# A hybrid RG-LRU and sparse-attention block on 8 cores: the input given feature-major and unnormalised, 1/rms applied late, tanh in place of sigmoid, merged pairs in the recurrent branch

## What was changed

- The host gives x a second time, as `x_feat`, feature-major (2048 features on partitions by 512 tokens), in four loads of 1 MB. `u_hi` and `u_lo` are made from it with the gain alone, without 1/rms, and the 64 transposes are gone. The first weight unit is rounded and split in four pieces between the features.
- Token-major x (4 MB) is still loaded, after the third unit's load, for the sums of squares. 1/rms goes into a row over all partitions by one matmul against ones (`scale_row`), and into a column of the own tokens (`rs_own`); it is applied where `rx`, the index scores, the attention scores, `v` and the own-token projections leave PSUM.
- Sigmoid is written as tanh of half the argument, with the factors 0.5 and the added 1 folded into later operations. In the recurrent branch both halves of a pair go through one instruction, the scan included; the mask on the input is replaced by zeros in the decay at eight places.
- In STEPS three `rx` units follow the first unit, own-token units are fewer at the beginning, `k` 0 and `k` 1 come during the last two pairs, and index steps stand at other places.

The diff, cut to its core:

```diff
     unit("ik")
-    do(("ik_out", 0))
-    for c in range(2):
-        unit("rx", c)
-        do(("rx_out", c))
-        some(3)
-    do(("split", 0))
+    unit("rx", 0)
+    do(("ik_out", 0), ("softplus",), *(("x_sum", t) for t in range(TT)), ("x_scale",))
+    do(("scale_turn",))
+    unit("rx", 1)
+    do(("scale_out",), ("rx_out", 0), ("conv", 0))
+    unit("rx", 2)
+    do(("rx_out", 1), ("conv", 1))
     some(2)
+    do(("rx_out", 2), ("split", 0))
+    some(2)
...
+        if n <= 2:
+            return (3, 3, 5)[n]
         return min(len(UNITS), max(n + LEAD_FEW, min(n + LEAD_MANY, FEW_FROM)))
...
         sp.dma_start(consts[:], dram["consts"]).then_inc(const_in, 16)
-        for t in range(TT):
-            sp.dma_start(xt[:, t], dram["x"][P * t:P * t + P, :]).then_inc(x_in[t], 16)
         for n, (kind, i, part) in enumerate(UNITS):
+            if n == 0:
+                sp.dma_start(x_feat[:, 0:4], dram["x_feat"][0].rearrange("p (c n) -> p c n", c=4)).then_inc(feat_in[0], 16)
+            if n == 1:
+                for q in range(1, 4):
+                    sp.dma_start(x_feat[:, 4 * q:4 * q + 4], dram["x_feat"][q].rearrange("p (c n) -> p c n", c=4)).then_inc(feat_in[q], 16)
+            if n == 3:
+                for t in range(TT):
+                    sp.dma_start(xt[:, t], dram["x"][P * t:P * t + P, :]).then_inc(x_in[t], 16)
...
-            A.activation(junk[:], xt[:, t], ACT.Square, accum_out=ss1[:, t:t + 1]).then_inc(x_sq, 1)
...
-            A.activation(u_hi[:, f], bank[1 + f % 7][:], ACT.Copy, scale=par(PR_GMIX, f)).then_inc(feat_hi, 1)
+        for q in range(4):
+            act.wait_ge(feat_in[q], 16)
+            for f in range(4 * q, 4 * q + 4):
+                A.activation(u_hi[:, f], x_feat[:, f], ACT.Copy, scale=par(PR_GMIX, f)).then_inc(feat_hi, 1)
+            if q == 0:
+                act.wait_ge(raw_in[RAW_PLACE[0][0]], 16)
+            A.copy(w_hi[HI_PLACE[0][0]][:, PIECES[q]], raw[RAW_PLACE[0][0]][:, PIECES[q]]).then_inc(first_hi, 1)
...
+        def x_sum(t):
+            act.wait_ge(x_in[t], 16)
+            A.activation(xt[:, t], xt[:, t], ACT.Square, accum_out=ss1[:, t:t + 1]).then_inc(x_sq, 1)
...
-                    A.activation(dst[:, j], bank[b][:], ACT.Sigmoid, bias=par(row, c)).then_inc(drained[b], 1)
+                    A.activation(dst[:, j], bank[b][:], ACT.Tanh, scale=0.5,
+                                 bias=half_bias[:, KR * gate + c:KR * gate + c + 1]).then_inc(drained[b], 1)
...
         def lru_scan(p):
-            for j in range(2):
-                act.wait_ge(lru_var, 2 * p + j + 1)
-                A.activation(rr[:, j], th[:, j], ACT.Sqrt).then_inc(lru_mult, 1)
+            act.wait_ge(lru_var, p + 1)
+            A.activation(rr[:], th[:], ACT.Sqrt, scale=0.25).then_inc(lru_mult, 1)
...
+            V.tensor_tensor(rx[:, c % 2], bank[b][:], scale_row, ALU.mult).then_inc(drained[b], 1)
...
-                V.tensor_tensor_scan(th[:, j], aa[:, j], ii[:, j], 0.0, ALU.mult, ALU.add).then_inc(lru_h, 1)
+            flat = [t[:].rearrange("p j n -> p (j n)") for t in (th, aa, ii)]
+            V.tensor_tensor_scan(*flat, 0.0, ALU.mult, ALU.add).then_inc(lru_h, 1)
...
-            for t in range(TT):
-                feature(f, t)
-            first_unit(f - 7)
...
                 for k in range(KD):
+                    if n == 0:
+                        pe.wait_ge(first_lo, k // 4 + 1)
+                        pe.wait_ge(feat_lo, k + 1)
                     ins = three(dst[:], wh[:, k], wl[:, k], u_hi[:, k], u_lo[:, k], k == 0, k == KD - 1)
+                    if n == 2 and k == 9:
+                        scale_turn()
...
+        def scale_turn():
+            dst = free(("scale_row",))
+            pe.wait_ge(ones_ok, 1)
+            pe.wait_ge(x_spread, TT)
+            T.matmul(dst[:], ones[:], spread[:].rearrange("p t n -> p (t n)"), start=True, stop=True).then_inc(misc_done, 1)
```

More of the change, by code:

```diff
@@ L94, in blocks @@
         return [(kind, i, part) for kind, n in kinds for i in range(n) for part in range(PARTS.get(kind, 1))]
-    own = blocks((("rg", 1), ("iq", 1))) + [("iq", 1, 0), ("iq", 1, 1), ("iq", 1, 2), ("iw", 0, 0), ("iq", 1, 3)]
-    own += [("rg", 1, part) for part in range(4)]
+    own = blocks((("rg", 1), ("iq", 1))) + [("rg", 1, 0), ("rg", 1, 1), ("iw", 0, 0), ("rg", 1, 2), ("rg", 1, 3)]
+    own += [("iq", 1, part) for part in range(4)]
     own += blocks((("q", 2), ("ga", 4), ("gb", 4), ("br", 4)))
@@ L102, in some, with some_index @@
             unit(*own.pop(0))
+    index = [("index", c) for c in range(KR)]
+    def some_index(n=0):
+        some(1)
+        do(*(index.pop(0) for _ in range(n)))
     unit("ik")
-    do(("ik_out", 0))
-    for c in range(2):
-        unit("rx", c)
-        do(("rx_out", c))
-        some(3)
-    do(("split", 0))
+    unit("rx", 0)
[3 more added lines that the diff above has]
+    do(("scale_out",), ("rx_out", 0), ("conv", 0))
@@ L112, in make_steps @@
+    unit("rx", 2)
+    do(("rx_out", 1), ("conv", 1))
     some(2)
-    index = [("index", c) for c in range(KR)] + [("index_sum",)]
+    do(("rx_out", 2), ("split", 0))
+    some(2)
     for p in range(KR // 2):
[L116 to L122, removed]
+        take = iter(((0, 0, 0, 0, 0), (0, 0, 0, 1, 1), (1, 1, 0, 0, 0), (2, 1, 1, 0, 0))[p])
@@ L140, in make_steps @@
-        some_index()
-    do(("lru_out", KR // 2 - 1))
+        some_index(next(take))
+        do(("gated", p), ("decay", p))
+        if p < 3:
+            do(("conv", 2 * p + 2))
+        do(("variance", p))
+        unit(*(("rx", 2 * p + 3) if p < 3 else ("k", 1)))
+        some_index(next(take))
+        do(("lru_scan", p))
+        some_index(next(take))
+        if p < 3:
+            do(("rx_out", 2 * p + 3), ("conv", 2 * p + 3))
+        do(("lru_out", p))
+        if p < 3:
+            unit(*(("rx", 2 * p + 4) if p < 2 else ("k", 0)))
+            some_index(next(take))
+            if p < 2:
+                do(("rx_out", 2 * p + 4))
+            do(("split", p + 1))
+            some_index(next(take))
@@ L158, in make_steps @@
     for hd in range(1, HEADS):
[L159 to L162, removed]
+        if hd > 1:
+            unit("k", hd)
+            do(("k_out", hd))
         for steps_beside in beside[hd]:
@@ L258, in place_banks, with take @@
     place, rank, uses, turn_of, ranks = {}, {}, [0] * 8, {}, {"turn": 0, "misc": 0}
-    def take(pool, banks, key):
+    def take(pool, banks, key, ranked=True):
         b = banks[turn_of.get(pool, 0) % len(banks)]
@@ L264, in take @@
         uses[b] += 1
-        if pool in ranks:
+        if pool in ranks and ranked:
             rank[key] = ranks[pool]
@@ L279, in place_banks @@
                     for gate in range(2):
-                        if c % 2 == 0 or gate == 0:
-                            take("misc", misc, ("gate", c, gate))
+                        if c % 2 == 0 or gate == 0 or c == KR - 1:
+                            take("misc", misc, ("gate", c, gate), c % 2 == 0 or gate == 0)
                         else:
@@ L293, in place_banks @@
             take("turn", turning, st)
+        elif st[0] == "scale_turn":
+            take("misc", misc, ("scale_row",))
+            take("misc", misc, ("scale_own",))
         elif st[0] in ("index", "scores", "pt", "pv", "turn_ctx"):
@@ L310, in build @@
     given("x", (S, D))
+    given("x_feat", (4, P, UNIT))
     given("consts", (P, CONSTS))
@@ L329, in build @@
     u_lo = at("u_lo", 36, [P, KD, S], F32R)
+    x_feat = at("x_feat_sb", 36, [P, KD, S])
     raw = [at(f"raw{r}", kb, [P, UNIT]) for r, (kb, _after, _until) in enumerate(RAW_PLACES)]
@@ L387, in build @@
     x_in = [sem(f"x_in{t}") for t in range(TT)]
+    feat_in = [sem(f"feat_in{q}") for q in range(4)]
     raw_in = [sem(f"raw_in{r}") for r in range(len(RAW_PLACES))]
@@ L527, in ik_out, with softplus, x_scale, scale_out @@
             act.wait_ge(unit_done, LAST_UNIT["ik", 0] + 1)
-            act.wait_ge(feat_t, KD)
             A.copy(ik_hi[:], bank[b][:]).then_inc(ik_rounded, 1)
-        def rx_out(c):
-            b, _use = PLACE["rx", c]
-            act.wait_ge(unit_done, LAST_UNIT["rx", c] + 1)
-            if c >= 2:
[L536 to L540, removed]
+        def softplus():
+            act.wait_ge(sp_step, 2)
+            A.activation(sp_t[:, 1], sp_t[:, 0], ACT.Exp, scale=-1.0).then_inc(sp_exp, 1)
+        def x_sum(t):
+            act.wait_ge(x_in[t], 16)
+            A.activation(xt[:, t], xt[:, t], ACT.Square, accum_out=ss1[:, t:t + 1]).then_inc(x_sq, 1)
+        def x_scale():
+            act.wait_ge(x_sq, TT)
+            A.activation(ss1, ss1, ACT.Sqrt, bias=eps, scale=1.0 / D).then_inc(x_root, 1)
+        def scale_out():
+            b, _use = PLACE["scale_own",]
+            misc_ready(act, ("scale_own",))
+            A.copy(rs_own, bank[b][:, 0:1]).then_inc(drained[b], 1)
+        def conv(c):
+            b, use = PLACE["rx", c]
+            act.wait_ge(drained[b], use + 1)
```

(119 more changed lines are left out.)

196 lines of the change are left out of this document (61 added, 135 removed).

## The program it belongs to

```python
u = rms_norm(h, norm_mix_g)            # h * rsqrt(mean(h*h) + eps) * g
rx, rgate, q, k, v, iq, ik, iw, gate_a, gate_b = split(u @ w_in)
xc = causal_depthwise_conv(rx, conv_w, conv_b)
# rg_lru(xc)
r = sigmoid(block_diag_linear(xc, w_r, b_r)); i = sigmoid(block_diag_linear(xc, w_i, b_i))
log_a = -8.0 * r * softplus(-lam)
a = exp(log_a); h_t = a * h_(t-1) + sqrt(-expm1(2 * log_a)) * i * xc
ya = h_t * gelu(rgate)
yb = dsa_sparse_attention(q, k, v, iq, ik, iw, slopes)   # index scores, top 128 keys, softmax
mixed = sigmoid(gate_a) * (ya @ w_branch_rnn) + sigmoid(gate_b) * (yb @ w_branch_attn)
h = h + mixed @ w_out
h = h + square(relu(rms_norm(h, norm_mlp_g) @ w_mlp_up)) @ w_mlp_down
return rms_norm(h, norm_final_g)
```

## Baseline

| | value |
|---|---|
| time, median | 951.02 us |
| profiled execution, its own time | 949.18 us |
| span of its slowest core (8 cores: 940.7 to 947.2) | 947.2 us |
| TensorE matmul busy | 806.5 us (85%) |
| VectorE busy | 699.4 us (74%) |
| ScalarE busy | 624.4 us (66%) |
| read from HBM | 260.62 MB |

### One profiled run, no edit

One profiled execution on the slowest core, in us unless ns is written; L12 is line 12 of the kernel. 1 busy time (PEld: TensorE's weight loads), 2 busy tenths in 40 slices (PEclk: granted clock), 3 DMA queues, 4 the chain that ended last, 5 costly groups with the idle time before them and its releaser, 6 DMA issues.

```text
span 946.4 us, 9230 instructions; the slowest of 8 cores (940.7 to 947.2 us)
## 1 busy us (share of the span) xinstructions
PE 806.5 (85%) x3532; PEld 624.7 (66%) x3532; DVE 699.4 (74%) x551; ACT 624.4 (66%) x565; POOL 3.9 (0%) x8
## 2 busy tenths in 40 slices
PE   2899998999999999999997888897777767766764
PEld 2778787878888888888876655775555544444443
DVE  4856769688799764553568979896778777777775
ACT  5738777976454764544366868996777766566654
POOL 0000000000000000000000000000000000000000
PEclk9999999999999999999999999998999999999998
DMA  9668366565786785888999999999999999999993
GB/s 284 204 204 244 100 230 220 195 219 159 236 254 211 241 252 177 263 267 270 332 341 342 301 336 348 343 324 317 347 347 344 330 341 343 343 329 344 348 327 106
DMA packets 37306, 261.74 MB, mean 277 GB/s; under 512 B 4176, under 2 KB 4304, under 8 KB 5840
## 3 DMA queue, kind: packets, MB, share of 16 engines
q1 hardware_dynamic: 36976, 260.64, 83.7%
q10 hardware_dynamic: 288, 0.52, 0.2%
HBM read 260.62 MB, written 0.52 MB: 276 GB/s over the span
## 4 chain that ended last, share of the span: by engine, by line
PE 44%; DMA 32%; DVE 12%; ACT 9%; issue 2%; SPq 0%; ACTq 0%; DVEq 0%
DMA raw<-w_dn 18%; DMA raw<-w_up 11%; DVE w_lo L746 10%; PE bank L1057 9%; PE bank L1058 9%; PE bank L1059 9%; PE bank L1149 7%; PE bank L1150 7%; ACT w_hi L502 6%; DMA raw<-w_ik 2%; PE bank L1167 1%; DMA raw<-w_iq 1%; DMA raw<-w_q 1%; PE bank L1063 1%; DVE xc L805 1%
## 5 line engine op out<-in xcount | busy, mean ns | idle before, releaser
L746 DVE TENSOR_TENSOR w_lo<-raw,w_hi 128x2048 fp32r<-128x2048 f32 x245 | 550.0, 2256 | 187.5 <-ACT w_hi L502 186.1
L502 ACT CAST w_hi<-raw 128x2048 fp32r<-128x2048 f32 x245 | 458.4, 1880 | 194.7 <-DMA raw<-w_dn 64.0
L1149 PE MATMUL bank<-w_hi,hid 128*128 128x512 f32 x256 | 107.4, 419 | 58.7 <-DVE w_lo L746 58.7
L1149 PE MATMUL bank<-w_hi,u 128*128 128x512 f32 x256 | 110.0, 430 | 33.1 <-DVE w_lo L746 32.0
L1057 PE MATMUL bank<-u_with_own,w_hi 128*128 128x512 f32 x272 | 108.8, 400 | 2.5 <-DVE w_lo L746 2.5
L1149 PEld LDWEIGHTS bank<-w_hi,hid 128*128 128x128 f32 x256 | 47.9, 187 | 95.2 <-DVE w_lo L746 86.6
L1059 PE MATMUL bank<-u_with_own,w_lo 128*128 128x512 f32 x272 | 107.2, 394 | 0.0
L1058 PE MATMUL bank<-u_lo,w_hi 128*128 128x512 f32 x272 | 107.1, 394 | 0.0
L1150 PE MATMUL bank<-w_lo,u 128*128 128x512 f32 x256 | 102.6, 401 | 0.0
L1150 PE MATMUL bank<-w_lo,hid 128*128 128x512 f32 x256 | 100.6, 393 | 0.0
L1149 PE MATMUL bank<-w_hi,u_with_own 128*128 128x512 f32 (+1 forms) x240 | 93.1, 390 | 0.0
(11 more groups left out here) (186 smaller groups left out, 837.9 us busy)
## 6 DMA issues: line engine op xcount, KB each, us to landing
raw<-w_up SPq DMA_DIRECT2D x64, 1024.0 KB, 30.4
raw<-w_dn SPq DMA_DIRECT2D x63, 1024.0 KB, 33.4
raw<-w_ga SPq DMA_DIRECT2D x16, 1024.0 KB, 8.3
raw<-w_gb SPq DMA_DIRECT2D x16, 1024.0 KB, 8.2
raw<-w_wo SPq DMA_DIRECT2D x16, 1024.0 KB, 16.4
raw<-w_rx SPq DMA_DIRECT2D x8, 1024.0 KB, 8.5
raw<-w_rg SPq DMA_DIRECT2D x8, 1024.0 KB, 7.8
raw<-w_iq SPq DMA_DIRECT2D x8, 1024.0 KB, 9.4
```

Source lines behind the costliest of these rows:

```text
L502: A.copy(w_hi[HI_PLACE[n][0]][:, 0:width(n)], raw[slot][:, 0:width(n)]).then_inc(hi_ready, 1)
L746: V.tensor_tensor(w_lo[slot][:, 0:w], raw[slot][:, 0:w], w_hi[HI_PLACE[n][0]][:, 0:w].bitcast(F32), ALU.subtract).then_inc(lo_ready, 1)
L1149: T.matmul(dst[:, 0:cols], a[:, k], wh[:, kk], start=k == 0, stop=False)
```

## Expected

TensorE was taken to bound the kernel up to about 450 us, then DMA transfers at 337 GB/s. Gains of 15 + 5 less 1 us for added matmuls and a wait gave 19 us, or 932; predicted 931 us, range 919 to 944.

## On the chip

The edit cost 1.7% of the run time.

The kernel after the change is slower: the ratio of its time to that of the kernel before is 1.0167 (95% interval 1.0117 to 1.0217, so whether it loses more than 2% stays open), and its profiled execution took 961.06 us against 949.18.

What follows compares the result with a forecast made beforehand.

Steps and rivals of the forecast that it cites:

- TensorE's early progress sets the end: Up to about 450 us TensorE is the limit; whatever it gains before then moves the end by the same amount.
- The start, 15 us sooner: At the kernel's beginning: without transposes waiting for normalised x, rx 0 starts near 29 us instead of 44.24, 15 us sooner.
- Fewer stalls in the recurrent branch, 5 us: In the gate chain, conversions come late; merged pairs and steps placed ahead should save some 5 us of TensorE stalls and clock loss.
- VectorE's and ScalarE's work after 450 us costs nothing: From about 450 us to the end DMA is saturated, so what the change does to VectorE and ScalarE there costs nothing.
- The counter-case: Early loads: 4 MB extra, 15 us, precede the fourth unit's load; waits eat the start's gain and stall first pairs: 955 us.

## Afterwards

### Why the prediction was wrong

The forecast was 931 us, 20 less than before; it came out 1.7% slower. The main cause is the new order of units and steps: put alone into the kernel before, with the convolution's first product as a step of its own and none of the new arithmetic, it made that kernel 3.5% slower (992.7 against 958.7 us, ratio 1.0347, interval 1.0303 to 1.0390). The reverse, the old order with the new arithmetic, was not run.

Two terms are needed below. A long unit is 1 MB of weights that TensorE multiplies over all 512 tokens, 48 matmuls or 11 us (among them `k` 0 to `k` 7, one for each attention head); a short unit is one over the core's own tokens, 8 matmuls or 1.8 us. Both cost VectorE the same 2.26 us for the remainder.

- **That TensorE's early progress sets the end: right.** The forecast said that before 450 us TensorE is the limit and after it the transfers, so a shift before 450 us reaches the end. The changed kernel was about 11 us behind at its 1,488th weight matmul (412 us before) and 9 at its 2,940th (923 us before).
- **The start, 15 us sooner: right.** The second unit was to begin near 29 us instead of 44.24; it began at 29.28 us. The median core was 15.3 us ahead there, and 16.0 us at 104 us.
- **Fewer stalls in the recurrent branch, 5 us: wrong, and the step that failed.** The forecast saw 1.9 us of missing TensorE time and 3.5 us for the clock in one window, and took it that merged pairs and steps placed ahead of their use save some 5 us of this and its like; what the new order takes from other places had no term in its sum. TensorE's waits between the start of the second unit and 250 us did not fall but rose, from 6.5 us (core 0 before) to 25.5 us (core 3 after), and the clock was below 1.00 in four of the windows up to 250 us instead of one. At equal work TensorE went from 15.3 us ahead to 9.2 us behind, 24.5 us. Some 20 of them went between 213 and 244 us, in and behind the last of the four channel pairs of the recurrent branch; some 7 had gone between 104 and 213 us and were not taken apart, and a little came back later.
- **That VectorE's and ScalarE's work after 450 us costs nothing: nothing speaks against it,** as TensorE fell no further behind there. What the forecast did not ask is when their work comes before 450 us. Busy times do not show it (VectorE 699.4 us before and 700.7 after). But a short unit takes TensorE less time than VectorE needs for its remainder, long units let VectorE catch up, and with four buffers for rounded units it cannot run far ahead. The change spends one long unit more ahead of the first pair, `k` 0 ahead of the last block-diagonal unit and `k` 1 in the middle of the last pair, where before `k` 0 covered the pair and `k` 1 the index scores. Behind `k` 1 stand five short units in a row; VectorE finished a remainder there every 3.7 us, and TensorE waited 7.45 us for the index scores and 5.29 us for a query block. That block's remainder, written before the last block-diagonal unit in the old order, had also moved to one short unit ahead of its use.
- **The clock made it dearer.** In 225 to 250 us the granted clock was 0.73, that is, at 1.2 GHz for about half of the time, beside the two waits; behind the second of them twelve matmuls took 5.3 us, one every 0.43 us where the pace is 0.23. The Trainium skill, "TensorE: Matmul & The Clock Gate", section "HAM oscillation — how this bites in real kernels", describes such a loss, work that starts at the low clock after a wait for its operands; the trace agrees with the 0.73.
- **The counter-case, the 4 MB of x ahead of the fourth unit, 955 us: the right side by another way.** The lead was still 16.0 us at 104 us, well after these loads, so they did not eat it; that its 955 us lies near the measured time is luck.
- **The late 1/rms is not the cause, as far as it was taken out.** With its passes on the two kinds of scores left out, the profiled execution took 959.92 instead of 961.06 us. Its passes on the `rx` units stayed in; TensorE waited for one of them once, 1.3 us.
- **The rest of the change did bring time.** The order alone put TensorE 34.7 us behind by the 1,488th weight matmul, the whole change 10.9 us: if the parts add up, which no run shows, the other parts are worth about 24 us, of which the start is 15. The other 9 were not taken apart. ScalarE's table loads fell from 24 to 15, at 1.28 us each. The Trainium skill, "ScalarE: Activation LUTs", section "What ACT_TABLE_LOAD costs", gives about 1,283 ns for one load, and this trace's mean is the same.

That the order matters in small amounts too was seen twice: two long units and the head sum moved in the kernel before cost 1.2% (963.2 us), and one long unit moved back in the changed kernel took it from 961 to 956 us (ratio 1.0048). What stays open is which order would keep the whole lead. With `k` 1 moved back and `k` 2 and `k` 3 drawn forward, the changed kernel was 8 to 10 us better behind the last pair, but kept only 4.6 of this to the end (953.8 us, ratio 1.0047). Moving both `k` 0 and `k` 1 back to where the old order has them cost 9.1 us in one wait ahead of the last block-diagonal unit (965.4 us).

### What to carry to other kernels

Where engines run through one list in order and converted buffers are few, long units are a stock that covers the slow chains of other engines: a unit placed "further ahead" takes that cover from somewhere, so count for each chain which long unit runs beside it, before and after. A gain at the start is only worth what the order keeps of it; compare two traces by the time of the n-th matmul, and the place of a loss shows at once. And test an order by putting it alone into the old kernel.

### What was not expected of the hardware

Only a size: a merged scan of 1,024 columns took 2.29 us and two of 512 took 1.21 us each, so merging the halves saves little per column; the merged products took 1.22 us against 2 x 0.69 us.
